# Modulation dot products moved ahead of the woven attention, and the low half of a normed tile moved from GpSimd to VectorE

### What is the reference?

```python
cond = jax.nn.silu(c)
mod = cond @ w_ada[l] + b_ada[l]
sh1, sc1, g1, sh2, sc2, g2 = jnp.split(mod[:, None, :], N_MOD, axis=-1)
h = _layer_norm(x) * (1.0 + sc1) + sh1
proj = h @ w_in[l]
...
o_a = _forgetting_attention(heads_a(q_a), heads_a(k_a), heads_a(v_a), f_a + b_f[l])
o_c = _chunk_band_attention(heads_c(q_c), heads_c(k_c), heads_c(v_c), rel_bias[l])
merged = (jax.nn.sigmoid(gate_a) * (o_a @ w_br_fox[l]) + jax.nn.sigmoid(gate_c) * (o_c @ w_br_chunk[l]))
mix = merged @ w_out[l]
x = _layer_norm(alpha * x + (1.0 + g1) * mix, ln1_g[l], ln1_b[l])
h = _layer_norm(x) * (1.0 + sc2) + sh2
u = _causal_depthwise_conv(h @ w_up[l], conv_w[l], conv_b[l])
```

### What does the change do?

At the front, VectorE takes two dots (16 and 17) instead of one ahead of the gate's absolute value, two (18 and 19) instead of one ahead of the log-sigmoid subtraction, and four more (20 to 23) after the decay's low part; the split of weight chunk 5 goes ahead of that low part. The weave then holds 24 dots instead of 30. In `pair_norm`, `H_lo` is computed by VectorE in one operation, (N1 + bias) - H_hi, after the next tile's first scaling; GpSimd's subtraction goes, and so does the ScalarE pass that wrote N1 plus its bias. ScalarE's write of the first norm's result (`one_.src(k)`) goes ahead of its rounding of `H_hi`.

```diff
-ADA_WOVEN = ADA_FIRST + 2
-ADA_BAND = ADA_FIRST + 8
+ADA_WOVEN = ADA_FIRST + 8
...
-                if t == ADA_BAND:
+                if t == ADA_WOVEN:
                     small_load(BAND, rows, "band_loaded")
...
-            def low_parts(n, source):
-
-                for k in range(KT):
-                    pool.wait_ge(*n.reach("rounded", k + 1))
-                    hi = H_hi[:, k, n.at:n.at + n.tok].bitcast(FP32)
-                    pool.wait_ge(sem("pair_whole"), k + 1)
-                    nc.gpsimd.tensor_tensor(H_lo[:, k, n.at:n.at + n.tok], source(k), hi, ALU.subtract).then_inc(n.sem("done"), 1)
-
-            low_parts(LN_MID, lambda k: N1[:, k, 0:SEQ])
...
                 for k in range(KT):
+                    act.wait_ge(*one_.reach("scaled", 2 * k + 1))
+                    activate(one_.src(k), N2[:, k, 0:SEQ], ACT.Identity, bias=one_.bias(k))
                     act.wait_ge(*one_.reach("scaled", 2 * k + 2))
                     activate(H_hi[:, k, META:TOK], N1[:, k, 0:SEQ], ACT.Identity, bias=two.bias(k)).then_inc(two.sem("rounded"), 1)
-                    activate(N1[:, k, 0:SEQ], N1[:, k, 0:SEQ], ACT.Identity, bias=two.bias(k)).then_inc(sem("pair_whole"), 1)
-                    activate(one_.src(k), N2[:, k, 0:SEQ], ACT.Identity, bias=one_.bias(k))
...
+                def low(k):
+                    dve.wait_ge(*two.reach("rounded", k + 1))
+                    vector.scalar_tensor_tensor(out=H_lo[:, k, META:TOK], in0=N1[:, k, 0:SEQ], scalar=two.bias(k),
+                                                in1=H_hi[:, k, META:TOK].bitcast(FP32), op0=ALU.add, op1=ALU.subtract
+                                                ).then_inc(two.sem("done"), 1)
+
                 for k in range(KT):
...
+                    if k:
+                        low(k - 1)
                     dve.wait_ge(*one_.reach("scaled", 2 * k + 1))
...
+                low(KT - 1)
...
-            take_ada(ADA_FIRST, ADA_FIRST + 1)
+            take_ada(ADA_FIRST, ADA_FIRST + 2)
             dve.wait_ge(sem("gate_raw"), 1)
             vector.scalar_tensor_tensor(out=F[:, 1, :], in0=F[:, 0, :], scalar=-1.0, in1=F[:, 0, :], op0=ALU.mult,
                                         op1=ALU.max).then_inc(sem("gate_abs"), 1)
             vector.tensor_scalar(F[:, 0, :], F[:, 0, :], 0.0, None, ALU.min).then_inc(sem("gate_min"), 1)
-            take_ada(ADA_FIRST + 1, ADA_WOVEN)
+            take_ada(ADA_FIRST + 2, ADA_FIRST + 4)
             dve.wait_ge(sem("gate_log"), 1)
             dve.wait_ge(sem("gate_min"), 1)
             vector.tensor_tensor(F[:, 0, :], F[:, 0, :], F[:, 1, :], ALU.subtract).then_inc(sem("gate_logsig"), 1)
             dve.wait_ge(sem("gate_logsig"), 1)
             vector.tensor_tensor_scan(F[:, 2, :], one[0:HEADS, :].to_broadcast([HEADS, SEQ]), F[:, 0, :], 0.0,
                                       ALU.mult, ALU.subtract).then_inc(sem("fox_scan"), 1)
+            split(At(5), words[5])
             dve.wait_ge(sem("fox_decay_hi"), 1)
             for at in (0, HEAD):
                 vector.tensor_tensor(F2[at + 32:at + 32 + HEADS, :], F[:, 2, :], F2[0:HEADS, :].bitcast(FP32), ALU.subtract
                                      ).then_inc(sem("fox_decay"), 1)
-            split(At(5), words[5])
+            take_ada(ADA_FIRST + 4, ADA_WOVEN)
             weave(front_steps(), front_dense(s))
```

### Where does the old version spend its time?

How to read it: one execution, slowest core, us unless ns; L and a number is a source line. 1 busy time by engine, 2 the same in 40 slices (tenths; PEclk the granted TensorE clock), 3 DMA queues, 4 the chain that set the end, 5 groups by cost and what they waited for, 6 DMA issues and landing times.

```text
span 1961.2 us, 26587 instructions
## 1 busy us (share of the span) xinstructions
PE 1926.4 (98%) x10911; PEld 1615.1 (82%) x10911; DVE 964.9 (49%) x1246; ACT 705.8 (36%) x926; POOL 33.8 (2%) x53
## 2 busy tenths in 40 slices
PE   7999999998999999999999999999999999999998
PEld 3778878867888888699999999888778888888886
DVE  7677643456555533464444333764455454444323
ACT  4544443436455421342222222554323332222212
POOL 0010000002000000000000000000000000000000
PEclk9999999999999999999999999999999999999999
DMA  7454423221222222222222223211122222222222
GB/s 308 172 172 161 141 70 125 86 105 49 104 86 87 92 89 91 91 87 86 86 86 79 89 88 108 89 65 44 65 86 86 96 98 86 107 86 80 97 93 73
DMA packets 34847, 195.45 MB, mean 100 GB/s; under 512 B 3680, under 2 KB 3696, under 8 KB 19552
## 3 DMA queue, kind: packets, MB, share of 16 engines
q1 hardware_dynamic: 29008, 173.55, 25.0%
q0 software_dynamic: 5776, 21.02, 3.3%
HBM read 192.46 MB, written 2.10 MB: 99 GB/s over the span
## 4 chain that ended last, share of the span: by engine, by line
PE 94%; DVE 3%; ACT 2%; issue 1%; DMA 0%; POOL 0%; DVEq 0%; ACTq 0%; POOLq 0%
PE PS L670 92%; PE PS L828 1%; DVE W_lo L1866 0%; ACT N L1375 0%; DMA X<-in_xT 0%; DVE N L2444 0%; DVE N L2385 0%; DVE ring L2545 0%; ACT W_hi L1375 0%; ACT H_hi L1375 0%; ACT X L1375 0%; DVE stats L1948 0%; DVE N L1884 0%; DVE N L2485 0%; PE PS L1088 0%
## 5 line engine op out<-in xcount | busy, mean ns | idle before, releaser
L670 PE MATMUL PS<-H_hi,W_hi 128*128 128x512 f32 (+1 forms) x1944 | 612.3, 349 | 7.7 <-POOL H_lo L655 3.8
L670 PE MATMUL PS<-H_hi,W_lo 128*128 128x512 f32 (+1 forms) x1944 | 615.2, 351 | 0.0
L670 PE MATMUL PS<-H_lo,W_hi 128*128 128x512 f32 (+1 forms) x1944 | 613.0, 349 | 0.0
L1866 DVE TENSOR_TENSOR W_lo<-W_raw,W_hi 128x2048 fp32r<-128x2048 f32 (+2 forms) x168 | 346.8, 2065 | 309.2 <-ACT W_hi L1375 309.0
L1375 ACT ACTIVATE W_hi<-W_raw 128x2048 fp32r<-128x2048 f32 (+3 forms) x169 | 291.7, 1727 | 356.0 <-PE PS L670 355.4
L670 PEld LDWEIGHTS PS<-H_hi,W_hi 128*128 128x128 f32 x1944 | 339.0, 188 | 60.5 <-issue 4.4
L670 PEld LDWEIGHTS PS<-H_lo,W_hi 128*128 128x128 f32 x1944 | 338.2, 188 | 49.0 <-issue 0.7
L670 PEld LDWEIGHTS PS<-H_hi,W_lo 128*128 128x128 f32 x1944 | 338.6, 188 | 47.6 <-issue 0.7
L670 PE MATMUL PS<-G_hi,W_lo 128*128 128x512 f32 (+1 forms) x704 | 210.2, 339 | 0.0
L670 PE MATMUL PS<-G_hi,W_hi 128*128 128x512 f32 (+1 forms) x704 | 209.6, 338 | 0.0
L670 PE MATMUL PS<-G_lo,W_hi 128*128 128x512 f32 (+1 forms) x704 | 209.3, 338 | 0.0
(11 more groups left out here) (315 smaller groups left out, 1952.9 us busy)
## 6 DMA issues: line engine op xcount, KB each, us to landing
W_raw<-in_wts SPq DMA_DIRECT2D x117, 1024.0 KB, 4.8
W_raw<-in_wdown SPq DMA_DIRECT2D x48, 704.0 KB, 4.1
ring<-in_wada POOLq DMA_DIRECT2D x32, 512.0 KB, 3.9
A_high<-in_wada SPq DMA_DIRECT2D x6, 1024.0 KB, 21.1
X<-in_xT SPq DMA_DIRECT2D x2, 1024.0 KB, 6.8
A_low<-in_wada SPq DMA_DIRECT2D x2, 1024.0 KB, 13.0
W_first<-in_wts SPq DMA_DIRECT2D x2, 1024.0 KB, 18.4
X<-in_xT POOLq DMA_DIRECT2D x1, 2048.0 KB, 9.7
```

What stands on the lines that cost most here:

```text
L670: return nc.tensor.matmul(*a, **kw)
L1866: vector.tensor_tensor(W_lo[:, c.odd, 0:size], W_raw[:, c.odd, 0:size], W_hi[:, c.odd, 0:size].bitcast(FP32), ALU.subtract).then_inc(w_lo, 1)
```

### How long did it take before?

| | |
|---|---|
| time, median of 3 | 1962.44 us (1962.42 to 1962.98) |
| profiled execution's own time | 1962.98 us |
| its span | 1961.2 us |
| TensorE busy, granted clock | 1926.4 us (98%), 0.999 |
| VectorE busy | 964.9 us (49%) |
| ScalarE busy | 705.8 us (36%) |
| GpSimd busy | 33.8 us (2%) |

### What happened to the run time?

New time over old: 1.0055, so slower.

| | before | after |
|---|---|---|
| time, median of 5 | 1962.42 us (1961.9 to 1962.98) | 1974.13 us (1971.43 to 1975.83) |
| span of the profiled execution | 1961.2 us | 1972.2 us |
| granted clock over the span | 0.999 | 0.995 |

The change made the kernel slower: 11.7 us between the medians, ratio 1.0055 with a 95% interval of 1.0044 to 1.0067. The times also scatter over 4.4 us; those before scatter over 1.1 us here and over up to 2.4 us beside the experiments. Ten further executions of the kernel after took 1971.1 to 1975.81 us, and the median of all fifteen is 1973.3 us, so the loss is known to about a microsecond.

The account below looks back on a forecast made before the run. The prediction took TensorE, busy for 98% of the span, to bound the kernel. Front 6.1 us plus pair norm 1.2 us made 7.3 us of loss, 1969.8 us, range 1965.8 to 1972.8.

Parts of the forecast that it names:

- TensorE has about 2.8 us of slack at the second pair of scores, and the dots use it up: Front: slack near 2.8 us between VectorE's first row maximum and TensorE's second scores; six dots ahead take 7.3 us.
- The second scores start at 82.35: Front: the last two dots wait for ring refills, so the second scores start at 82.35 instead of 76.28, 6.1 us later.
- A lower clock counts only for the upper bound: Front: an idle stretch of 4 us could lower the clock for a while; counted only in the upper bound.
- The dots taken out of the weave give nothing back: Weave: the dots taken out return almost nothing, because TensorE hardly waited there.
- The pair norm loses 1.2 us: Pair norm: first low tile 1.35 us sooner, but about 2.9 us a tile on VectorE; eighth tile about 1.2 us worse.
- The sum: Whole kernel: 6.1 us from the front plus 1.2 us from the pair norm, 7.3 us slower, 1969.8 us.

### Why was the prediction wrong, and where it was right?

The direction and the mechanism were right, the size was not: 7.3 us were forecast, 1969.8 us with a range up to 1972.8 us, and 1974.13 us was measured, 11.7 us over before. With the changed front and the pair norm of before it took 8.3 us more than before, with the changed pair norm alone 2.5 us more. Main cause: VectorE must now do six more modulation dots before the first row maximum of the attention, and their ring of two buffers can't be refilled in time. VectorE stood 7.5 us waiting for transfers; with those six transfers left out and all dots in place the kernel took 1965.08 us, within 0.1 us the time of the pair norm's change alone (1965.15 us), and TensorE waited 0.43 us.

- **TensorE has about 2.8 us of slack at the second pair of scores, and the dots use it up.** Right. TensorE starts these scores when ScalarE has taken the exponentials of the first pair, behind VectorE's first maximum. With all six dots in place and no transfer to wait for, that maximum came at 75.45 us and the second scores at 76.62. Before, these came at 72.31 and 76.28: a maximum 3.1 us later moved the scores by 0.3 us, so the slack was 2.8 us.
- **The second scores start at 82.35.** The first term that was mis-sized: they started at 83.99. The prediction took 4.0 us for every refill, the median of transfers between 40 and 110 us. The two that were needed first took 5.4 and 5.5 us, with the DMA engines 91% busy from 60.7 to 66.2 us, and the dot on the first of them started at 66.12 and not near 65.3. Of the last two, the first took 3.7 us and the second, issued 1.2 us behind it, 4.9 us; in the pair between them, issued at 67.65 and 68.91, it was 3.7 and 4.7. The trace of before already showed the longer time: its two transfers of that stretch took 4.9 and 5.0 us. The Trainium skill, "DMA: Bandwidth & Descriptors", section "Anatomy of one DMA — SWDGE (gpsimd) path", fits 2.0 us plus bytes over 436 GB/s, from which I estimate 3.2 us for 512 KB; the trace does not agree, as the quickest ring transfer in it took 3.6 us.
- **A lower clock counts only for the upper bound.** The step that failed most, as the profiled execution has it. After TensorE's second wait (3.38 us) the granted clock was 0.50, the 1.2 GHz level, until about 89 us, and the work between the second and the third scores took 7.68 us instead of 5.27: 2.4 us. With idle matmuls in the waits the clock stayed at 1.00, the second scores stood at 84.06, and that work took 5.30 us. The prediction had an idle stretch of 4 us in its own sums and put no price on it in the sum. The Trainium skill, "TensorE: Matmul & The Clock Gate", section "What's actually happening", says that throttled is the default state and activity releases it; the trace agrees: 0.50 behind the wait, 0.96 in 89 to 94 us. The loss varies: 1.3 us in the profiled execution of the changed front with the pair norm of before. What it is in the median is not shown: with the idle matmuls the kernel took 1972.69 us, 10.5 us over before instead of 11.7, and the scatter of both is larger than this difference.
- **The dots taken out of the weave give nothing back.** Right: TensorE waits for the attention's ScalarE result behind 100 us for 0.5 us before and 0.5 us after, and the kernel after is 10.2 us behind at 163 us and still at 408 us.
- **The pair norm loses 1.2 us.** Right in its cause, too small. The first low tile did come sooner, by 1.2 us against the reciprocal (forecast 1.35). But a tile takes 2.98 us and not 2.9, as the low half takes 0.67 us of VectorE and waits 0.2 us for ScalarE's rounding ahead of it. Over seven tiles that is 0.6 us more. The larger part of the loss arises in the first three of them, where TensorE has only six matmuls a tile and follows VectorE at 2.95 us instead of 2.2: 2.2 us; the next four, with twelve matmuls each, take 2.98 instead of 2.81 us: 0.7 us. Less the 1.2 us of the sooner start, the eighth tile is 1.7 us late. TensorE's work behind it came 1.9 us late in the trace, and the pair norm's change alone measured 1965.15 against 1962.65 us.
- **The sum.** 7.7 + 2.4 + 1.9 = 12.0 us in the trace by 843 us, against 6.1 + 0 + 1.2. Three terms all erred the same way. The profiled span is only 11.0 us longer, as the matmuls between 877 and 1179 us ran 1.3 us quicker in this execution, which no term foresaw and which stays open. Putting four of the six dots back between the steps of the attention gave 1968.38 us: the new order ahead of the decay (two dots and the weight split) cost 2.5 us of TensorE's time, of which I estimate 0.9 us for the split, and the last four dots, with their second round of refills, the rest of the front.

### What carries over to other kernels?

Work on an engine with idle time is free only if its data is there: before moving a step forward, count how many buffers are loaded ahead of it, and price each further one with a transfer of that very stretch (4.9 us here), not with a median of a longer one (4.0 us). An engine at 98% busy can pay a wait twice, once in time and once at the lower clock behind it; the second part belongs into the sum. When work moves from a slow engine to the one that sets the cadence, compare the new cadence with the consumer's, tile by tile, before the gain of the first tile: here 2.98 us stood against 2.2 us while TensorE had six matmuls a tile, and against 2.8 us once it had twelve.

### What was not expected of the hardware?

After waits of about the same length TensorE's clock did not always fall. In the execution of the whole change it idled 3.21 us, ran three matmuls of 512 columns at full rate and then had a granted clock of 0.52 from 75.6 to 79 us. With the changed front and the pair norm of before (2.98 us) and with four of the six dots put back (3.03 us) the matmuls behind that wait kept 0.39 to 0.40 us each. The lower level after the second wait lasted to about 86.6 us in the former (wait of 4.62 us) and to about 89 us in the whole change (3.38 us).

The clock also fell where TensorE had no such wait. With the six transfers left out it was 0.50 from about 1954 us, behind a stretch of matmuls of 1 and 128 columns in which TensorE never stood still for 0.2 us, and the next eight matmuls took 2.09 us instead of the 1.17 us of the kernel before.
